# Projecting keys, values and index columns before the queries in a sparse-attention decoder block

**Trace summary.** One profiled execution on the slowest core, in us unless ns is written; L12 is line 12 of the kernel. 1 busy time (PEld: TensorE's weight loads), 2 busy tenths in 40 slices (PEclk: granted clock), 3 DMA queues, 4 the chain that ended last, 5 costly groups with the idle time before them and its releaser, 6 DMA issues.

```text
span 1565.5 us, 19499 instructions
## 1 busy us (share of the span) xinstructions
PE 1476.7 (94%) x6820; PEld 1056.6 (67%) x6820; DVE 1209.5 (77%) x875; ACT 1024.4 (65%) x791; POOL 354.0 (23%) x296
## 2 busy tenths in 40 slices
PE   6998889995999999999999999999999999999983
PEld 5876667873666666766676666766676666676662
DVE  4478773617887888888888888888888888888881
ACT  4243564313676777777777777777777777777771
POOL 2150000005613222222222322222222222232212
PEclk9999799997999999999999999999999999999996
DMA  7311112263799999999999999999999999999943
GB/s 246 108 56 64 54 55 108 107 269 125 280 390 366 372 371 381 381 380 381 377 372 379 381 376 378 377 377 386 375 376 369 380 382 375 385 380 378 380 136 123
DMA packets 101455, 467.11 MB, mean 298 GB/s; under 512 B 14241, under 2 KB 14753, under 8 KB 68657
## 3 DMA queue, kind: packets, MB, share of 16 engines
q1 hardware_dynamic: 91088, 439.01, 73.0%
q0 software_dynamic: 10336, 27.70, 7.3%
HBM read 447.08 MB, written 19.60 MB: 298 GB/s over the span
## 4 chain that ended last, share of the span: by engine, by line
PE 85%; DVE 6%; DMA 3%; ACT 3%; issue 2%; POOL 1%; SPq 0%; POOLq 0%; ACTq 0%; PEldq 0%; DVEq 0%
PE ps L1342 26%; PE ps L1344 26%; PE ps L1343 26%; PE ps L1564 1%; PE ps L1581 1%; PE ps L1572 1%; DVE score L1043 1%; DVE top L1041 1%; DMA late_dram<-xy,y_tab 1%; DVE score L1025 1%; DMA late_dram<-X 1%; PE ps L1426 1%; ACT whi L744 1%; DMA xy<-h_dram,gather_tab 1%; DVE wlo L968 1%
## 5 line engine op out<-in xcount | busy, mean ns | idle before, releaser
L1214 DVE TENSOR_TENSOR lo<-raw,hi 128x2048 fp32r<-128x2048 f32 x384 | 874.3, 2290 | 175.6 <-ACT hi L859 175.5
L859 ACT ACTIVATE hi<-raw 128x2048 fp32r<-128x2048 f32 x384 | 735.7, 1916 | 204.1 <-PE ps L1344 203.1
L1342 PE MATMUL ps<-hi,xeh 128*96 128x512 f32 x1024 | 408.3, 399 | 0.0
L1344 PE MATMUL ps<-hi,xel 128*96 128x512 f32 x1024 | 403.2, 394 | 0.0
L1343 PE MATMUL ps<-lo,xeh 128*96 128x512 f32 x1024 | 403.0, 394 | 0.0
L1342 PEld LDWEIGHTS ps<-hi,xeh 128*96 128x96 f32 x1024 | 165.8, 162 | 79.8 <-DVE lo L1214 11.4
L1344 PEld LDWEIGHTS ps<-hi,xel 128*96 128x96 f32 x1024 | 165.9, 162 | 72.1
L1343 PEld LDWEIGHTS ps<-lo,xeh 128*96 128x96 f32 x1024 | 166.1, 162 | 67.1
L1342 PE MATMUL ps<-hi,aTh 128*96 128x512 f32 x512 | 204.9, 400 | 5.5 <-DVE aTl L1233 5.5
L1344 PE MATMUL ps<-hi,aTl 128*96 128x512 f32 x512 | 202.7, 396 | 0.0
L1343 PE MATMUL ps<-lo,aTh 128*96 128x512 f32 x512 | 202.4, 395 | 0.0
(11 more groups left out here) (220 smaller groups left out, 1346.5 us busy)
## 6 DMA issues: line engine op xcount, KB each, us to landing
raw<-in_w_gate_up_dram SPq DMA_DIRECT2D x256, 1024.0 KB, 7.8
raw<-in_w_down_dram SPq DMA_DIRECT2D x128, 1024.0 KB, 7.6
wraw<-in_w_in_dram SPq DMA_DIRECT2D x7, 2048.0 KB, 7.8
wraw<-in_w_out_dram SPq DMA_DIRECT2D x2, 2048.0 KB, 7.9
gates<-in_x_dram SPq DMA_DIRECT2D x4, 512.0 KB, 5.2
wraw<-in_w_attn_up_dram SPq DMA_DIRECT2D x2, 1024.0 KB, 5.1
wraw<-in_w_pool_up_dram SPq DMA_DIRECT2D x2, 1024.0 KB, 7.3
X<-in_x_dram SPq DMA_DIRECT2D x4, 512.0 KB, 5.0
```

Source lines behind the costliest of these rows:

```text
L859: s.activation(hi[:, half_of(off), :], raw[:, slot_of(off), :], ACT.Copy).then_inc(ehi_done, 1)
L1214: v_.tensor_tensor(lo[:, half_of(off), :], raw[:, slot_of(off), :], hi[:, half_of(off), :].bitcast(F32), ALU.subtract).then_inc(elo_done, 1)
L1342: m_(o, ah, bh, start=start, stop=False)
L1344: return m_(o, al, bh, start=False, stop=stop)
```

**Old kernel.**

- median of 3 runs: 1568.84 us (1566.57 to 1571.57)
- the profiled execution: 1567.08 us, span 1565.5 us
- TensorE matmul (PE) busy: 1476.7 us, 94%
- VectorE (DVE) busy: 1209.5 us, 77%
- ScalarE (ACT) busy: 1024.4 us, 65%
- GpSimd (POOL) busy: 354.0 us, 23%
- granted TensorE clock, mean: 0.972

**Task.**

```python
h = rmsnorm(x, norm_mix[l])
proj = h @ w_in[l]
q, k, v, iq, ik, iw, u, ga, gp = split_columns(proj)   # 512, 64, 64, 256, 32, 8, 512, 1024, 1024 columns
...
rel = jax.nn.relu(jnp.einsum('bqhd,bsd->bqhs', iqb.astype(f32), ikf))
score = jnp.einsum('bqh,bqhs->bqs', iwb.astype(f32), rel)
score = jnp.where(causal[None], score, NEG_INF)
_, sel = lax.top_k(score, n_keys)                      # n_keys = 128
ks = gather_rows(k, sel).astype(f32)
vs = gather_rows(v, sel).astype(f32)
...
p = jax.nn.softmax(logits, axis=-1)
return jnp.einsum('bqhk,bqkd->bqhd', p, vs).astype(q.dtype)
...
mixed = (jax.nn.sigmoid(ga) * (y_attn @ w_attn_up[l])
         + jax.nn.sigmoid(gp) * (y_pool @ w_pool_up[l]))
x = x + mixed @ w_out[l]
x = x + expert_ffn(h2, ...)                            # top 4 of 32 experts, clamped SwiGLU
```

**Change tried.** The first two loads of projection weights swap their column ranges, so the first four pieces project keys and values, index queries, and index keys and weights; the queries follow in pieces 4 to 7. VectorE's evacuation follows the new order. The transposes of values and index weights move from behind piece 8 to behind piece 4. Index products and ReLUs move from pieces 9 to 14 to pieces 5 to 10, adding the heads from pieces 10 to 15 to pieces 6 to 11. The 16 search rounds of tile 1 go from two groups of eight (pieces 13 and 15) to four groups of four (pieces 12 to 15). Tile 2 keeps three rounds in each of pieces 16 to 19, and its last four rounds all stand in the first attention step. Tile 3 has four rounds in each of attention steps 1 to 4, where it had 2, 4, 5 and 5.

```diff
                 if g < 2:
-                    sp.dma_start(dst, w_in_c[:, :, 512 * g:512 * g + 512]).then_inc(done, 16)
+                    c0 = 512 * (1 - g)
+                    sp.dma_start(dst, w_in_c[:, :, c0:c0 + 512]).then_inc(done, 16)
...
-                if 9 <= i < 9 + 2 * (NT - 1):
-                    relus(1 + (i - 9) // 2, (i - 9) % 2)
+                if 5 <= i < 5 + 2 * (NT - 1):
+                    relus(1 + (i - 5) // 2, (i - 5) % 2)
...
                 src = ps[:, i % 2, :]
-                if i < Q_PIECES:
-                    last = v_.tensor_copy(qT[:, i, :], src)
-                elif i == 4:
+                j = (i + 4) % U_PIECE
+                if j < Q_PIECES:
+                    last = v_.tensor_copy(qT[:, j, :], src)
+                elif j == 4:
...
-                elif i < 7:
-                    last = v_.tensor_copy(iqT[:, i - 5, :], src)
+                elif j < 7:
+                    last = v_.tensor_copy(iqT[:, j - 5, :], src)
...
-                if i == U_PIECE:
+                if i == 5:
                     dve.wait_ge(v_turned, 1)
...
-                if 10 <= i < 10 + 2 * (NT - 1):
-                    add_heads(1 + (i - 10) // 2, (i - 10) % 2)
+                if 6 <= i < 6 + 2 * (NT - 1):
+                    add_heads(1 + (i - 6) // 2, (i - 6) % 2)
                 if i == FIRST_LOGITS + 1:
                     mask_logits(0)
-                if i in (13, 15):
-                    topk(1, 8 * (i == 15), 8 + 8 * (i == 15))
+                if 12 <= i < 16:
+                    topk(1, 4 * (i - 12), 4 * (i - 11))
                 if 16 <= i < 20:
                     topk(2, 3 * (i - 16), 3 * (i - 15))
...
-                if a < 2:
-                    topk(2, 12 + 2 * a, 14 + 2 * a)
+                if a < 1:
+                    topk(2, 12, 16)
                 if 1 <= a < 5:
-                    topk(3, (0, 2, 6, 11)[a - 1], (2, 6, 11, 16)[a - 1])
+                    topk(3, 4 * (a - 1), 4 * a)
...
-                pe.wait_ge(evac_dve, 8)
+                pe.wait_ge(evac_dve, 4)
...
-                if i == U_PIECE:
+                if i == 4:
                     turn_values()
-                if 9 <= i < 9 + 2 * (NT - 1):
-                    index_products(1 + (i - 9) // 2, (i - 9) % 2)
+                if 5 <= i < 5 + 2 * (NT - 1):
+                    index_products(1 + (i - 5) // 2, (i - 5) % 2)
```

**Outcome.** The edit saved 0.67% of the run time.

| | before | after |
|---|---|---|
| median, the runs of both interleaved | 1568.84 us (1562.06 to 1571.57, 7 runs) | 1556.61 us (1549.44 to 1562.11, 7 runs) |
| ratio | | 0.9933, 95% interval 0.9913 to 0.9954 |
| the profiled execution | 1567.08 us, span 1565.5 us | 1555.94 us, span 1554.2 us |

The account below looks back on a forecast made before the run. The prediction took VectorE to set the pace from the last projection piece ahead of attention onward. It summed 14.8 - 2.4 + 4, about 16 us of gain, to 1553 us, 8 in 10 between 1546 and 1563 us.

Parts of the forecast that it names:

- what comes sooner: Up to and entering attention: second masking 14.8 us sooner, less 2.4 us for two search rounds in the first attention step.
- the main step: Pieces before attention: head adding moves four pieces forward, where VectorE is half idle; second masking 14.8 us sooner.
- VectorE gets level with TensorE and masks the second logits 14.8 us sooner: At attention's start: VectorE no longer runs behind; second masking starts near 140.5 us in place of 155.3 us.
- two rounds come back into the first attention step and cost 2.4 us: First attention step: two rounds of the second search return, 2 x 1.2 us, taking 2.4 us off the gain.
- the clock gives 4 us back: 140 to 200 us: TensorE's clock shortfall is 12 us, about half already counted as idle, some stays; 4 us gained.
- The way to no gain: Adding falls behind beside query copies and GpSimd's pooling, attention swallows the rest as waits: 1566 us; chance 0.11 within 0.3%.

**Why the prediction was right, and where its sum was not.**

The kernel went from 1568.84 to 1556.61 us (ratio 0.9933, 0.9913 to 0.9954); 1553 us was predicted, with 1546 to 1563 us as the range. The direction, the stage and the kind of cause held. The sum was 16 us where 12.2 us were measured by the medians, and it was put together from terms of which one was far too large and one too small.

In the profiled executions the changed kernel reaches attention 5.9 us sooner. In attention it saves 0.6 us of TensorE's idle time and 6.0 us of its busy time, and the untouched rest takes 1.3 us back. The prediction had 14.8 - 2.4 = 12.4 us for what comes sooner, where these stages show 6.5 us, and 4 us for the clock, where they show 6.0 us. That the sum came so near the measured gain is partly luck, as the two errors stand against each other.

**The main cause.** In the kernel before, the search for tile 1's keys stood in two blocks of eight rounds, the first of them (7.8 us) between two groups of head adding. ScalarE waited 7.7 us, with the next ReLU, for the adding that stood behind this block; then VectorE waited 3.0 us for ScalarE. So the first logits were masked at 140.6 us, ScalarE waited 5.5 us for them with the gate of piece 19 behind, and TensorE stood still for 5.1 us at the entrance to attention. With nothing changed but these 16 rounds, put down as four groups of four in pieces 12 to 15, the first masking came at 134.3 us, that gate at 140.2 in place of 146.1 us, and the kernel took 0.9950 of the time before (0.9928 to 0.9971). With the rest of the search's new placement too, and still nothing moved forward, it took 0.9917 (0.9892 to 0.9942). The last gate was then out at 239.7 us, where the whole change has it at 239.4 us and the kernel before at 251.9 us.

**What the forward move is worth.** Alone, with the search in its old place, it took 0.9958 (0.9939 to 0.9977), with the gate of piece 19 at 140.5 us and the last gate at 244.3 us. It does away with the same pause by another way, ending the adding near 106.8 us in place of 126.6 us. So the two halves of the change don't add up: alone they give 5.7 us and 5.9 us of the first stage's 5.9 us, and with the search spread, moving forward brings nothing more that was measured (0.9917 without it, 0.9933 with it). The prediction gave it as the main step.

**That VectorE gets level with TensorE and masks the second logits 14.8 us sooner.** This step failed. They were masked 8.0 us sooner, at 147.2 us. The prediction saw that VectorE is half idle in the earlier pieces, but not why. Two things held up the adding:

- A loop between two engines. VectorE's adding frees ScalarE's next ReLU; behind that ScalarE makes a high part, VectorE its low part, and only then comes the next adding. The changed kernel, at 81 to 93 us:

```profile
82.27 4.11 DVE L1027 SCALAR_TENSOR_TENSOR score<-prob,iw,score 128x384 f32<-128x384 f32 x4
86.41 0.29 DVE L1031 TENSOR_TENSOR score<-score,diag 128x128 f32<-128x128 f32 x1
86.47 1.89 ACT L768 ACTIVATE prob<-ps 128x2048 f32<-128x2048 f32 x1 [3.89 <-DVE score L1027]
88.25 1.04 ACT L745 ACTIVATE whi<-wraw 128x1024 fp32r<-128x1024 f32 x1
...
89.40 1.23 DVE L969 TENSOR_TENSOR wlo<-wraw,whi 128x1024 fp32r<-128x1024 f32 x1 [2.69 <-ACT whi L745]
90.54 1.26 DVE L1024 TENSOR_SCALAR score<-prob,iw 128x512 f32<-128x512 f32 x1
```

  From one adding (82.3 us) to the next (90.5 us) it is 8.3 us, and VectorE stands idle for 2.7 us of it. TensorE needs 6.3 us for a piece with its index products (the copies of queries that wait for it start at 62.6 and 68.9 us), and 5.4 us for one without. With the adding put ahead of the low part the adding ended at 97.8 us in place of 106.5 us.
- GpSimd. Four operations on 512 elements took 3.1 us before the change and 6.1 us after it, because the last two groups now ran beside GpSimd's window sums. All adding took 19.3 us before, 23.1 us after, and 15.1 us with the window sums held back behind the search. The Trainium skill, "SBUF — State Buffer", section "SBUF: two separate sides", says that VectorE and GpSimd take turns on a shared pair of ports when a VectorE instruction has two inputs in SBUF and GpSimd reads SBUF. These runs agree: the 21 operations with two such inputs fell from 949 to 618 ns on average. The three operations that weigh one tensor with no second one beside it fell too, from 675 to 412 ns.

With the window sums held back the second masking came at 143.6 us, with the adding put first at 145.1 us, and not at 140.5 us. What is left is VectorE's own program order, which the prediction left out of this step. In both kernels VectorE first waits (3.6 and 3.3 us) for a high part that ScalarE makes behind the first exponentials, to 138.8 and 140.3 us, and then a low part and three search rounds, 4.8 us, stand ahead of the masking.

**That two rounds come back into the first attention step and cost 2.4 us.** The size was right: the third masking was 5.5 us sooner, the second 8.0 us. But no such cost shows at the end of attention. With groups of four and the rounds inside attention left where they had been, the last gate came at 240.8 us, not sooner than the 239.7 us with them moved.

**That the clock gives 4 us back.** This was too small. Between the gate of piece 19 and the last gate, TensorE was idle for 12.6 us before and 12.0 us after, while its busy time went from 93.1 to 87.1 us at the same number of instructions, the granted clock from 0.89 to 0.95: 6.0 us in the profiled executions. Before, pauses of 5.1, 3.0 and 2.5 us were each followed by stretches at the lower of the clock's two levels (1.2 in place of 2.4 GHz). The stretches behind them had a clock of 0.64 and 0.67, then 0.51 and 0.81, then 0.50 and 0.60. With 40 matmuls of no use in these pauses, 20 of them inside the stage, it took 99.3 us in place of 105.8 us. The Trainium skill, "TensorE: Matmul & The Clock Gate", section "Why this matters for your kernels", warns that a long enough pause between bursts of matmuls brings the clock down. The trace agrees for three pauses; a fourth, of 2.9 us at 199.7 us, was followed by a clock of 1.00. Nor does the length alone decide in the other kernels. A pause of 2.5 us near 165 us was followed by a low clock in the changed kernel, but not in the one with groups of four alone. Their stretches of 165 to 170 us, first after the change, then with groups of four alone (the granted clock is the third number from the end; from 170 to 175 us it is 1.00 in both):

```profile
165.00:170.00 5.00, 3.28 (x17) 3.05 (x18) 4.86 (x9) 3.08 (x5) 0.00 (x0) 0.66 0.00 0
```

```profile
165.00:170.00 5.00, 2.26 (x19) 2.03 (x19) 4.58 (x7) 4.02 (x7) 0.00 (x0) 1.00 0.00 0
```

So what lowers the clock behind one pause and not behind another isn't shown, and how much of the 6.0 us is had in every execution stays open. The kernel with filled pauses was timed at a ratio of 0.9988 (0.9973 to 1.0002), less than its profile shows; its mean granted clock rose from 0.973 to 0.977 over the timed executions, from 0.972 to 0.979 in the profiled ones.

All kernels by stage, in the profiled execution (us; idle is the time between the gates less TensorE's busy time; last, the profiled execution's time and the median of its kernel):

| kernel | gate of piece 19 | last gate | between | TensorE busy | idle | clock | profiled, median |
|---|---|---|---|---|---|---|---|
| before | 146.1 | 251.9 | 105.8 | 93.1 | 12.6 | 0.89 | 1567.1, 1568.8 |
| the change | 140.2 | 239.4 | 99.1 | 87.1 | 12.0 | 0.95 | 1555.9, 1556.6 |
| moved forward alone | 140.5 | 244.3 | 103.9 | 90.1 | 13.8 | 0.92 | 1564.2, 1561.5 |
| search placed anew alone | 140.3 | 239.7 | 99.4 | 85.5 | 13.9 | 0.97 | 1554.4, 1553.7 |
| groups of four alone | 140.2 | 240.8 | 100.6 | 85.1 | 15.4 | 0.97 | 1553.2, 1560.5 |
| the change, window sums late | 140.1 | 236.9 | 96.8 | 86.3 | 10.5 | 0.96 | 1549.5, 1553.6 |
| the change, adding ahead of the low part | 141.6 | 238.3 | 96.7 | 86.5 | 10.2 | 0.96 | 1557.9, 1555.6 |
| before, pauses filled | 146.8 | 246.1 | 99.3 | 90.1 | 9.2 | 0.98 | 1561.5, 1565.7 |

**The way to no gain** that the prediction named was that adding would fall behind beside the copies of queries and GpSimd's sums, and attention would swallow the rest. The first half of it happened (23.1 us of adding in place of 19.3 us), the second did not: attention got shorter.

The timed ratios of the variants, 0.9917 to 0.9958, overlap in large part. The time of the last gate tells their profiled executions apart, but the granted clock is part of it, and several of these executions lie well beside their kernel's median. The gate of piece 19 is the firmer figure: it comes at 140.1 to 141.6 us in every kernel that spreads the search or moves the adding, whether the profiled execution was a fast one or not. Behind the last gate the same instructions took 1310.7 to 1318.2 us in the profiled executions, a spread of 7.5 us, more than half of the gain; so whether 0.9917 is less than 0.9950, for the part of the search's placement inside attention, isn't settled (its last gate is 1.1 us sooner).

**What to carry to other kernels.**

When a slow engine has spare work to place, look for the point where another engine waits for its next small result, and don't put a long block in front of that. Here 16 search rounds as four blocks in place of two (ratio 0.9950) were by themselves worth about as much as reordering eight projection pieces with the work that hangs on them (0.9958). Idle time of an engine is only free for moved work if it isn't one link of a loop with another engine, so follow one turn of the loop in the timeline before counting it as room. Where TensorE's pauses are followed by a lower clock, count a pause at its length and at the slow time behind it, and look at more than one execution: here a pause of the same length at nearly the same place had slow time behind it in one kernel and none in another.

**What the runs showed of the hardware.**

- VectorE's `scalar_tensor_tensor` with both tensors in SBUF took 949 ns on average beside GpSimd's window sums and 618 ns without; the search's max over 256 elements took 0.42 and 0.43 us beside the last of these sums and 0.43 us without.
- Pauses of 5.1, 3.0 and 2.5 us of TensorE were followed by stretches with a granted clock of 0.50 to 0.87, another of 2.9 us by 1.00. A pause of 2.5 us was followed by 0.66 and 1.00 in the changed kernel and by 1.00 throughout with groups of four alone. Filling the first three with work of no use shortened the stage that they were in by 6.5 us in the profiled execution; the timed ratio was 0.9988 (0.9973 to 1.0002).
